# Embedding projection of the first 512 tokens between the feed-forward loop and the gates, its result held in SBUF

## The chip, the cores and the metric

The kernel runs on one core of a Trainium2 chip. The metric is the device time of one execution in microseconds (us); a run is one execution, and the median of several runs is compared. The engines are called by their names here and by short forms in the rows: TensorE (PE; its weight loads PEld), VectorE (DVE), ScalarE (ACT), GpSimd (POOL) and SyncE (SP), whose queue issues most of the transfers. Each engine works its own list of instructions in order, and semaphores tie the lists together.

## The reference

One layer of a hybrid block on 1024 tokens of width 1024, all in float32. The part that matters here is its end:

```python
x = x + jnp.square(jax.nn.relu(rmsnorm(x, g_ffn) @ w_ff1)) @ w_ff2
gate = jax.nn.sigmoid(rmsnorm(x, g_ple) @ w_ple_gate)     # 1024 x 1024
x = x + gate * (p @ w_ple_proj)                           # p: 1024 x 256
return rmsnorm(x, g_final)
```

Ahead of it stand an input projection, a recurrent branch, windowed attention and an output projection, which the change doesn't touch except in ScalarE's queue.

## The kernel before, in words

Everything lies transposed: `xT` holds the residual with features on the partitions (8 tiles of 128) and the 1024 tokens along them. A matrix product in float32 accuracy is made of three passes: each operand is split into a rounded high part and a remainder, `hi` and `lo`, and `passes` issues hi*hi, hi*lo and lo*hi into the same PSUM bank. Of the weights ScalarE makes the high part from `stage` (`high`), GpSimd the low part (`low`); of the activations ScalarE makes the high part (`split_high`), VectorE the low part (`split_low`). Weights come in pieces of 128x2048, each as two halves through four places of `stage`, loaded by the SP queue as GpSimd frees them; split pieces lie in two slots of `w_hi` and `w_lo`.

The feed-forward loop has 16 blocks. In its last block VectorE adds each finished group to `xT` (`add_ff`), and for the first 512 tokens (half 0) ScalarE and VectorE split the result at once as the operand of the gates. `ple_high` on ScalarE makes high part and square of each tile; GpSimd adds the squares up through a ring of two (`sums`, `add_square`), and TensorE sums over partitions by a product with ones (`sum_rows`); ScalarE takes the root (`root`), VectorE the reciprocal (`invert`).

Then come the gates in three parts of 512, 256 and 256 tokens. Gate group q (8 for each part) is `gate`: 24 matmuls into bank q % 2, started when the group two before has been read by VectorE (`gate_scale`, semaphore `gate_scaled`). After each pair of gate groups TensorE runs two groups of `project`, 6 matmuls each, the embedding projection p @ w_ple_proj, into banks 2 and 3. VectorE multiplies the sigmoid by the projection and adds it to `xT` (`gate_add`); ScalarE makes the sigmoids and squares for the last norm; GpSimd adds these and makes the low part of the next gate piece. The projection weight comes as piece 1 among the gate pieces, through `stage`, ScalarE and GpSimd like the others, while the loop ends. VectorE splits the 8 tiles of half 1 (tokens 512 to 1023) between its scaling of gate 0 and that of gate 1, and writes scaled output tiles (`out_tile`) between the gates of parts 1 and 2. The operand p is loaded by a transfer from ScalarE's queue before the loop and split in block 0.

PSUM has 8 banks of 512 columns. In the loop banks 0 to 3 belong to the first product, 4 to 7 to the second.

The lines that the prediction speaks of: L451 to L453 are the three passes, L499 the sum over partitions, L1029 a low split, L1034 a reciprocal, L1338 the scaling of a gate, L1346 the multiply with the projection, L1348 the addition to `xT`, L359 GpSimd's low part of a weight half, L730 ScalarE's high part, L744 and L752 the high split and the square.

Of the kernel before, what the change touches and what calls it, by code (L numbers as in the profile page):

```python
# [13 lines left out]
P = 128  # L14
# [74 lines left out]
def build(nc, x, p, vectors, gates_w, w_in, w_out, w_ff1, w_ff2, w_ple_gate, w_ple_proj, alibi, out):  # L89
    ctx = ExitStack()  # L90
    with ctx:
# [55 lines left out]
        pw_lo = at("pw_lo", Q + 8 * KB, [P, PIECE], F32R)  # L147
        gt = at("gt", G, [P, 2, HALF])
# [27 lines left out]
        vec_in, gatew_in, bias_in, p_in = sem("vec_in"), sem("gatew_in"), sem("bias_in"), sem("p_in")  # L176
        first_w_in, first_x_in, last_done = sem("first_w_in"), sem("first_x_in"), sem("last_done")
# [41 lines left out]
        def slot(n):  # L219

            return (n - (n > GATE_FIRST)) % 2
# [56 lines left out]
        def _(sp):  # L278
# [42 lines left out]
            for i in range(1 + GATE_PIECES * len(PARTS)):  # L321

                if i == 1:
                    load_piece(GATE_FIRST + i, w_ple_proj, 0)
                else:
                    load_piece(GATE_FIRST + i, w_ple_gate, (0 if i == 0 else i - 1) % GATE_PIECES)
# [18 lines left out]
        def _(pool):  # L345
# [7 lines left out]
            def low(s, dst=None):  # L353

                n = s // 2
                pool.wait_ge(w_high, s + 1)
                o = (s % 2) * HP
                lo, hi = (w_lo[:, slot(n), o:o + HP], w_hi[:, slot(n), o:o + HP]) if dst is None else dst
                pool.tensor_tensor(lo, stage[:, s % STAGES, :], hi, ALU.subtract).then_inc(w_split, 1)  # L359
# [64 lines left out]
            s0 = 2 * (GATE_FIRST + 1)  # L424
            for s in (s0, s0 + 1):
                o = (s % 2) * HP
                low(s, (pw_lo[:, o:o + HP], pw_hi[:, o:o + HP]))
            low(s0 + 2)
            low(s0 + 3)
            sums(SS_PLE + 1, sq2, acc2)  # L430
            for q in range(len(PARTS) * KD):
                if q >= 2:
                    add_square(pool, SS_FIN + (q - 2) // KD, (q - 2) % KD, sq2, acc2)
                if q % 2 == 1 and q // 2 + 2 < GATE_PIECES * len(PARTS):
                    low(2 * (GATE_FIRST + 3 + q // 2))
                    low(2 * (GATE_FIRST + 3 + q // 2) + 1)
# [11 lines left out]
        def _(pe):  # L448
# [220 lines left out]
            def gate(part, i, m):  # L669

                n = GATE_FIRST + (0 if part == 0 and i == 0 else 1 + i + GATE_PIECES * part)
# [13 lines left out]
            def project(part, m):  # L685

                q, tok, width = KD * part + m, tokens(part), PARTS[part][1]
                if q == 0:
                    pe.wait_ge(w_split, 2 * (GATE_FIRST + 1) + 2)
                if m == 0 and part < 2:  # L690
                    pe.wait_ge(pp_ready, 2 * part + 2)
                if q >= 2:
                    pe.wait_ge(x_gated, 2 * (q - 2) + 1)
                for k in range(2):
                    c = k * D + m * P
                    last = passes(bank[2 + q % 2][:, 0:width], pw_hi[:, c:c + P], pw_lo[:, c:c + P],
                                  pT_hi[:, k, tok], pT_lo[:, k, tok], k == 0, k == 1)
                last.then_inc(ple_done, 1)

            for part in range(len(PARTS)):  # L700
# [739 lines left out]
```

## Time and profile before

| what | value |
|---|---|
| runs, median of 3 | 1176.55 us (1175.78 to 1176.6) |
| span of the profiled execution, first to last instruction | 1174.1 us |
| TensorE busy in it | 1120.6 us (95%) |
| VectorE, ScalarE, GpSimd busy | 692.3, 363.6, 394.9 us |
| mean granted clock of TensorE | 0.985 |

The runs are timed whole; the profile gives for its own execution only the span, which leaves out what lies before the first and after the last instruction. TensorE's busy time is modelled: a matmul's row is longer than the distance to the next one, because they overlap. So its pace is read from the distance of starts, and its losses from gaps.

### The profile page before, as it was taken

How to read it: one execution, taken by the hardware profiler on the slowest of the kernel's cores; microseconds unless marked ns; L12 is line 12 of the kernel's file. 1: busy time of each engine (PE TensorE's matmuls, PEld its weight loads, DVE VectorE, ACT ScalarE, POOL GpSimd, SP SyncE). 2: the span in 40 equal slices, each digit the busy share in tenths (PEclk: the TensorE clock that was granted, in tenths of full speed). 3: DMA queues.
4: the chain of work that ended last, by engine and by line, in shares of the span. 5: the costliest groups of instructions: out<-in, count | busy, mean ns of one | idle time of the engine just before them, and what ended most of it. 6: DMA issues, size and time to landing. Idle time of an engine off the chain costs nothing.

```text
span 1174.1 us, 13976 instructions
## 1 busy us (share of the span) xinstructions
PE 1120.6 (95%) x5196; PEld 922.6 (79%) x5196; DVE 692.3 (59%) x869; ACT 363.6 (31%) x597; POOL 394.9 (34%) x207
## 2 busy tenths in 40 slices
PE   7999899899989999999999999999999999989996
PEld 5777688677768888888888888888888888867995
DVE  6966848767996445445444444444444434586677
ACT  8544554345532211211111111111111111445445
POOL 2633252330481311311311212212213113376874
PEclk9999999899989999999999999999999999989998
DMA  7211102110221111111211201211211211122243
GB/s 269 73 36 36 36 1 81 37 37 1 72 72 36 52 56 36 55 52 36 63 44 36 71 36 36 71 36 36 71 36 41 66 36 53 54 72 72 99 153 109
DMA packets 22481, 69.43 MB, mean 59 GB/s; under 512 B 2352, under 2 KB 4400, under 8 KB 22448
## 3 DMA queue, kind: packets, MB, share of 16 engines
q1 hardware_dynamic: 22176, 67.95, 17.1%
q10 hardware_dynamic: 272, 1.05, 0.2%
q8 instruction: 20, 0.33, 0.1%
q14 instruction: 13, 0.11, 0.0%
HBM read 64.79 MB, written 4.19 MB: 59 GB/s over the span
## 4 chain that ended last, share of the span: by engine, by line
PE 84%; DVE 10%; issue 3%; ACT 1%; DMA 1%; SPq 0%; DVEq 0%
PE bank L451 27%; PE bank L452 27%; PE bank L453 27%; DVE h_lo L1029 4%; DVE xT L1257 1%; DVE r_mix L1034 1%; PE bank L541 1%; DVE scaled L1255 1%; PE bank L569 1%; DMA stage<-in_w_in 1%; PE bank L555 1%; DVE o_ring L1354 1%; PE bank L499 1%; DVE acc L272 0%; DVE xT L1305 0%
## 5 line engine op out<-in xcount | busy, mean ns | idle before, releaser
L451 PE MATMUL bank<-h_hi,w_hi 128*128 128x512 f32 (+1 forms) x1056 | 407.6, 386 | 25.3 <-DVE h_lo L1029 17.5
L452 PE MATMUL bank<-h_lo,w_hi 128*128 128x512 f32 (+1 forms) x1056 | 400.4, 379 | 0.0
L453 PE MATMUL bank<-h_hi,w_lo 128*128 128x512 f32 (+1 forms) x1056 | 400.3, 379 | 0.0
L421 POOL TENSOR_TENSOR w_lo<-stage,w_hi 128x1024 fp32r<-128x1024 f32 x64 | 152.6, 2405 | 524.4 <-ACT w_hi L927 524.4
L1305 DVE TENSOR_TENSOR xT<-bank,xT 128x512 f32<-128x512 f32 x256 | 176.2, 690 | 142.7 <-PE bank L453 142.4
L451 PEld LDWEIGHTS bank<-h_hi,w_hi 128*128 128x128 f32 x1056 | 200.7, 190 | 72.7 <-issue 10.2
L452 PEld LDWEIGHTS bank<-h_lo,w_hi 128*128 128x128 f32 x1056 | 200.8, 190 | 37.3 <-issue 1.7
L453 PEld LDWEIGHTS bank<-h_hi,w_lo 128*128 128x128 f32 x1056 | 200.3, 190 | 37.4
L451 PE MATMUL bank<-u_hi,w_hi 128*128 128x512 f32 x512 | 199.2, 389 | 0.0
L452 PE MATMUL bank<-u_lo,w_hi 128*128 128x512 f32 x512 | 199.2, 389 | 0.0
L453 PE MATMUL bank<-u_hi,w_lo 128*128 128x512 f32 x512 | 199.2, 389 | 0.0
L1290 DVE SCALAR_TENSOR_TENSOR relu<-bank,r_ffn 128x512 f32<-128x512 f32 x64 | 44.2, 691 | 213.4 <-PE bank L453 212.9
L927 ACT ACTIVATE w_hi<-stage 128x1024 fp32r<-128x1024 f32 x64 | 64.0, 1048 | 286.9 <-DVE xT L1305 286.9
L359 POOL TENSOR_TENSOR w_lo<-stage,w_hi 128x1024 fp32r<-128x1024 f32 x45 | 120.7, 2702 | 86.9 <-ACT w_hi L730 86.9
L938 ACT ACTIVATE u_hi<-relu 128x512 fp32r<-128x512 f32 x64 | 40.5, 633 | 279.4 <-DVE relu L1290 279.4
L451 PEld LDWEIGHTS bank<-u_hi,w_hi 128*128 128x128 f32 x512 | 96.1, 188 | 19.9
L452 PEld LDWEIGHTS bank<-u_lo,w_hi 128*128 128x128 f32 x512 | 96.1, 188 | 19.9
L453 PEld LDWEIGHTS bank<-u_hi,w_lo 128*128 128x128 f32 x512 | 96.1, 188 | 19.9
L272 POOL TENSOR_TENSOR acc<-acc,sq 128x512 f32<-128x512 f32 (+1 forms) x60 | 77.8, 1297 | 53.3 <-ACT sq L752 39.0
L1029 DVE SCALAR_TENSOR_TENSOR h_lo<-xT,vec,h_hi 128x512 fp32r<-128x512 f32 x48 | 62.6, 1325 | 3.7 <-ACT h_hi L744 3.5
L1294 DVE TENSOR_TENSOR usq<-relu 128x512 f32<-128x512 f32 x64 | 50.1, 783 | 2.2
L730 ACT ACTIVATE w_hi<-stage 128x1024 fp32r<-128x1024 f32 x45 | 44.9, 1046 | 6.1 <-PE bank L453 6.1
(141 smaller groups left out, 845.6 us busy)
## 6 DMA issues: line engine op xcount, KB each, us to landing
stage<-in_w_ff SPq DMA_DIRECT2D x64, 512.0 KB, 3.3
stage<-in_w_ple_gate SPq DMA_DIRECT2D x24, 512.0 KB, 3.3
stage<-in_w_in SPq DMA_DIRECT2D x13, 512.0 KB, 3.3
stage<-in_w_out SPq DMA_DIRECT2D x8, 512.0 KB, 3.5
xT<-in_x SPq DMA_DIRECT2D x7, 512.0 KB, 9.4
out_x<-o_ring SPq DMA_DIRECT2D x4, 512.0 KB, 4.0
out_x<-o_ring SPq DMA_DIRECT2D x7, 256.0 KB, 2.2
pT<-in_p ACTq DMA_DIRECT2D x1, 1024.0 KB, 7.7
```

Source lines behind the costliest of these rows:

```text
L272: eng.tensor_tensor(dst, dst, src, ALU.add).then_inc(sq_used, 1)
L359: pool.tensor_tensor(lo, stage[:, s % STAGES, :], hi, ALU.subtract).then_inc(w_split, 1)
L421: pool.tensor_tensor(w_lo[:, n0 % 2, o:o + HP], stage[:, s0 % STAGES, :], w_hi[:, n0 % 2, o:o + HP], ALU.subtract).then_inc(w_split, 1)
L451: pe.matmul(o, whi, hh, start=first, stop=False)
L452: pe.matmul(o, whi, hl, start=False, stop=False)
L453: return pe.matmul(o, wlo, hh, start=False, stop=last)
L730: act.activation(hi, stage[:, s % STAGES, :], ACT.Copy).then_inc(w_high, 1)
L927: act.activation(w_hi[:, n0 % 2, o:o + HP], stage[:, s0 % STAGES, :], ACT.Copy).then_inc(w_high, 1)
L1029: dve.scalar_tensor_tensor(out=o, in0=src, scalar=scale, in1=hi, op0=ALU.mult, op1=ALU.subtract).then_inc(h_ready, 1)
L1290: dve.scalar_tensor_tensor(out=relu[:, j % 2, :], in0=bank[j][:, :], scalar=0.0, in1=r_ffn[:, half(hf)], op0=ALU.max, op1=ALU.mult).then_i ...
L1294: dve.tensor_tensor(usq[:, j % 2, :], relu[:, j % 2, :], relu[:, j % 2, :], ALU.mult).then_inc(u_sq, 1)
L1305: dve.tensor_tensor(dst, bank[4 + q % 4][:, :], dst, ALU.add).then_inc(y_added, 1)
```

## The change

The projection weight no longer passes through `stage` and GpSimd. Two transfers from ScalarE's queue, behind that of p, bring it raw into SBUF (`pw_raw`); in block 0 ScalarE makes its high part and VectorE its low part, in place. The projection of part 0 (8 groups) runs right after the loop, ahead of the first gate, through banks 0 to 3; ScalarE copies each group to `kept` in SBUF (`keep`), in space that the loop has left, and `gate_add` of part 0 reads `kept` instead of a bank. Gate 0 and 1 wait for the copies that free their banks. The projections of parts 1 and 2 stay where they were. Around it ScalarE's order changes: the copies alternate with high splits and squares of half 1, and the root for half 0 stands behind six of these. VectorE splits six tiles of half 1 ahead of the reciprocal and two behind its scaling of gate 0.

```diff
+        pw_raw = at("pw_raw", Q + 8 * KB, [P, PIECE])
+        kept = at("kept", Y, [P, KD, HALF])
 # GpSimd
             sums(SS_PLE, sq2, acc2)
-            s0 = 2 * (GATE_FIRST + 1)
-            for s in (s0, s0 + 1):
-                o = (s % 2) * HP
-                low(s, (pw_lo[:, o:o + HP], pw_hi[:, o:o + HP]))
-            low(s0 + 2)
-            low(s0 + 3)
+            low(2 * (GATE_FIRST + 1))
+            low(2 * (GATE_FIRST + 1) + 1)
             sums(SS_PLE + 1, sq2, acc2)
 # TensorE, gate
                 if q >= 2:
                     pe.wait_ge(gate_scaled, q - 1)
+                else:
+                    pe.wait_ge(pp_kept, 4 + q + 1)
 # TensorE, project
-                if q >= 2:
-                    pe.wait_ge(x_gated, 2 * (q - 2) + 1)
+                if part == 0:
+                    o = bank[q % 4]
+                    if q >= 4:
+                        pe.wait_ge(pp_kept, q - 3)
+                else:
+                    o = bank[2 + q % 2]
+                    if q < KD + 2:
+                        pe.wait_ge(pp_kept, q - 1)
+                    else:
+                        pe.wait_ge(x_gated, 2 * (q - 2) + 1)
...
+            for m in range(KD):
+                project(0, m)
+            pe.wait_ge(y_added, 4 + 16 * FF_BLOCKS)
+            sum_rows(SS_PLE, acc2, 4)
             for part in range(len(PARTS)):
                 for i in range(GATE_PIECES):
                     for m in range(2):
                         gate(part, i, m)
-                        if part == 0 and i == 0 and m == 0:
-                            pe.wait_ge(y_added, 4 + 16 * FF_BLOCKS)
-                            sum_rows(SS_PLE, acc2, 4)
-                    for m in range(2):
-                        project(part, 2 * i + m)
+                    if part >= 1:
+                        for m in range(2):
+                            project(part, 2 * i + m)
 # ScalarE
             act.dma_start(pT[:, :, :], p.rearrange("(k q) t -> q k t", q=P)).then_inc(p_in, 16)
+            act.wait_ge(h_ready, H_FFN)
+            for h in range(2):
+                act.dma_start(pw_raw[:, h * HP:(h + 1) * HP], w_ple_proj[0, h]).then_inc(pw_in, 16)
...
+            act.wait_ge(pw_in, 32)
+            for h in range(2):
+                o = slice(h * HP, (h + 1) * HP)
+                act.activation(pw_hi[:, o], pw_raw[:, o], ACT.Copy).then_inc(pw_high, 1)
...
+            def keep(m):
+                act.wait_ge(ple_done, m + 1)
+                act.activation(kept[:, m, :], bank[m % 4][:, :], ACT.Copy).then_inc(pp_kept, 1)
...
-            ple_high(0)
-            project_high()
+            for k in range(KD):
+                ple_high(k, 0)
+            keep(0)
+            keep(1)
             act.wait_ge(ff2_done, 16 * FF_BLOCKS)
-            gate_high(GATE_FIRST + 2)
+            gate_high(GATE_FIRST + 1)
+            for k in range(6):
+                keep(2 + k)
+                ple_high(k, 1)
             root(SS_PLE, 4, r_mix, D)
-            ple_high(1)
+            for k in range(6, KD):
+                ple_high(k, 1)
 # VectorE
+            for h in range(2):
+                o = slice(h * HP, (h + 1) * HP)
+                dve.wait_ge(pw_high, h + 1)
+                dve.tensor_tensor(pw_lo[:, o], pw_raw[:, o], pw_hi[:, o], ALU.subtract).then_inc(pw_ready, 1)
...
+            for i in range(6):
+                split_low(H_PLE + KD + i, xT[:, i, half(1)], v_ple[:, i:i + 1], i, 1)
             invert(SS_PLE, r_mix)
...
-                dve.wait_ge(ple_done, q + 1)
-                dve.tensor_tensor(g, bank[2 + q % 2][:, 0:width], g, ALU.mult).then_inc(x_gated, 1)
+                if q < KD:
+                    dve.wait_ge(pp_kept, q + 1)
+                    projected = kept[:, q, :]
+                else:
+                    dve.wait_ge(ple_done, q + 1)
+                    projected = bank[2 + q % 2][:, 0:width]
+                dve.tensor_tensor(g, projected, g, ALU.mult).then_inc(x_gated, 1)
```

On ScalarE, behind the last high split and square of half 0 (`h_hi` and `sq`), the list before goes on with the projection weight, the next gate piece (`w_hi`) and the root (`r_mix`):

```order
L752 ACTIVATE sq_89<-xT 128x512 [waits sq_used]
L730 ACTIVATE pw_hi<-stage 128x1024 [waits stage_in0]
L730 ACTIVATE pw_hi<-stage 128x1024 [waits stage_in1]
L730 ACTIVATE w_hi<-stage 128x1024 [waits stage_in2,ff2_done]
L730 ACTIVATE w_hi<-stage 128x1024 [waits stage_in3]
L758 ACTIVATE r_mix<-bank,eps 128x512 [waits ss_done]
L744 ACTIVATE h_hi<-xT,vec 128x512 [waits y_added]
L752 ACTIVATE sq_89<-xT 128x512 [waits sq_used]
```

The same place in the changed list, whose line numbers are its own; `ple_done` counts projection groups:

```order
L758 ACTIVATE sq_91<-xT 128x512 [waits sq_used]
L971 ACTIVATE kept<-bank 128x512 [waits ple_done] x2
L736 ACTIVATE w_hi<-stage 128x1024 [waits stage_in0,ff2_done]
L736 ACTIVATE w_hi<-stage 128x1024 [waits stage_in1]
L971 ACTIVATE kept<-bank 128x512 [waits ple_done]
L750 ACTIVATE h_hi<-xT,vec 128x512 [waits y_added]
L758 ACTIVATE sq_91<-xT 128x512 [waits sq_used]
L971 ACTIVATE kept<-bank 128x512 [waits ple_done]
L750 ACTIVATE h_hi<-xT,vec 128x512 [waits y_added]
L758 ACTIVATE sq_91<-xT 128x512 [waits sq_used]
```

The projection weight is gone from here, eight copies have come, and the root has moved behind six rounds of copy, split and square.

On VectorE, from the last addition of the loop to the first two gates, before:

```order
L1305 TENSOR_TENSOR xT<-bank,xT 128x512 [waits ff2_done]
L1029 SCALAR_TENSOR_TENSOR h_lo<-xT,vec,h_hi 128x512 [waits h_high]
L1034 RECIPROCAL r_mix<-r_mix 128x512 [waits rms_done]
L1338 TENSOR_TENSOR gt<-bank,r_mix 128x512 [waits gate_done,dve_chain]
L1029 SCALAR_TENSOR_TENSOR h_lo<-xT,vec,h_hi 128x512 [waits h_high] x8
L1338 TENSOR_TENSOR gt<-bank,r_mix 128x512 [waits gate_done]
L1346 TENSOR_TENSOR gt<-bank,gt 128x512 [waits ple_done,gate_sig]
L1348 TENSOR_TENSOR xT<-xT,gt 128x512 [waits x_gated]
```

And in the changed list:

```order
L1322 TENSOR_TENSOR xT<-bank,xT 128x512 [waits ff2_done]
L1046 SCALAR_TENSOR_TENSOR h_lo<-xT,vec,h_hi 128x512 [waits h_high] x7
L1051 RECIPROCAL r_mix<-r_mix 128x512 [waits rms_done]
L1361 TENSOR_TENSOR gt<-bank,r_mix 128x512 [waits gate_done,dve_chain]
L1046 SCALAR_TENSOR_TENSOR h_lo<-xT,vec,h_hi 128x512 [waits h_high] x2
L1361 TENSOR_TENSOR gt<-bank,r_mix 128x512 [waits gate_done]
L1374 TENSOR_TENSOR gt<-kept,gt 128x512 [waits pp_kept,gate_sig]
L1376 TENSOR_TENSOR xT<-xT,gt 128x512 [waits x_gated]
```

Six low splits of half 1 have moved ahead of the reciprocal, two stay between the scalings of gate 0 and gate 1, and the multiply has `kept` in place of a bank.

## Rows read from the trace of the kernel before

**Rows 1.** The page: span, and the chain that ended last, by engine.
```profile
span 1174.1 us, 13976 instructions
...
PE 84%; DVE 10%; issue 3%; ACT 1%; DMA 1%; SPq 0%; DVEq 0%
```

**Rows 2.** Timeline of TensorE, 1034 to 1139: start, duration, [idle before <- releaser].
```profile
1034.27 0.39 PE L451 MATMUL bank<-h_hi,w_hi 128*128 128x512 f32 x1
...
1040.33 0.50 PE L451 MATMUL bank<-h_hi,w_hi 128*128 128x512 f32 x1 [1.79 <-DVE h_lo L1029]
...
1043.10 0.80 PE L451 MATMUL bank<-h_hi,w_hi 128*128 128x512 f32 x1 [1.81 <-DVE h_lo L1029]
...
1055.80 0.39 PE L451 MATMUL bank<-h_hi,w_hi 128*128 128x512 f32 x1
...
1061.01 0.39 PE L453 MATMUL bank<-h_hi,w_lo 128*128 128x512 f32 x1
...
1063.31 0.50 PE L451 MATMUL bank<-h_hi,w_hi 128*128 128x512 f32 x1 [1.91 <-DVE gt L1338]
...
1071.60 1.02 PE L499 MATMUL bank<-acc,ones 128*128 128x512 f32 x2
...
1099.71 0.28 PE L451 MATMUL bank<-h_hi,w_hi 128*128 128x256 f32 x1
...
1106.90 0.28 PE L451 MATMUL bank<-h_hi,w_hi 128*128 128x256 f32 x1
...
1138.97 0.38 PE L451 MATMUL bank<-h_hi,w_hi 128*128 128x256 f32 x1 [2.26 <-DVE gt L1338]
```

**Rows 3.** Windows, TensorE: stretch, length, busy (instructions), granted clock, DMA share, GB/s.
```profile
1043.10:1049.00 5.90, 5.90 (x12) 0.50 0.26 89
1138.90:1142.00 3.10, 3.03 (x25) 1.00 0.94 246
```

**Rows 4.** Timeline of ScalarE, 1034 to 1049.
```profile
1034.47 2.01 ACT L730 ACTIVATE w_hi<-stage 128x1024 fp32r<-128x1024 f32 x2 [4.00 <-PE bank L453]
1046.50 0.69 ACT L758 ACTIVATE r_mix<-bank,eps 128x512 f32<-128x512 f32 x1 [10.01 <-PE bank L499]
1047.08 0.71 ACT L744 ACTIVATE h_hi<-xT,vec 128x512 fp32r<-128x512 f32 x1
...
1048.21 0.71 ACT L744 ACTIVATE h_hi<-xT,vec 128x512 fp32r<-128x512 f32 x1
```

**Rows 5.** Timeline of VectorE, 1047 to 1104.
```profile
1047.22 3.35 DVE L1034 RECIPROCAL r_mix<-r_mix 128x512 f32<-128x512 f32 x1 [4.17 <-ACT r_mix L758]
...
1051.21 11.44 DVE L1029 SCALAR_TENSOR_TENSOR h_lo<-xT,vec,h_hi 128x512 fp32r<-128x512 f32 x8
...
1083.59 0.69 DVE L1338 TENSOR_TENSOR gt<-bank,r_mix 128x512 f32<-128x512 f32 x1 [4.75 <-PE bank L453]
1085.02 0.69 DVE L1346 TENSOR_TENSOR gt<-bank,gt 128x512 f32<-128x512 f32 x1 [0.74 <-ACT gt L977]
...
1097.19 0.69 DVE L1338 TENSOR_TENSOR gt<-bank,r_mix 128x512 f32<-128x512 f32 x1 [3.01 <-PE bank L453]
1098.62 0.69 DVE L1346 TENSOR_TENSOR gt<-bank,gt 128x512 f32<-128x512 f32 x1 [0.74 <-ACT gt L977]
...
1103.72 0.41 DVE L1338 TENSOR_TENSOR gt<-bank,r_mix 128x256 f32<-128x256 f32 x1
```

**Rows 6.** The tiles `gt`, 1050 to 1104: count, duration in ns, least/median/most.
```profile
L1346 DVE TENSOR_TENSOR gt<-bank,gt x8: 673/681/692, 1063.2 to 1100.9; 128x512 f32<-128x512 f32 x8
L1348 DVE TENSOR_TENSOR xT<-xT,gt x8: 692/1905/2674, 1063.9 to 1101.6; 128x512 f32<-128x512 f32 x8
```

**Rows 7.** Timeline of GpSimd: the weight halves of gate 10's piece.
```profile
1100.40 5.66 POOL L359 TENSOR_TENSOR w_lo<-stage,w_hi 128x1024 fp32r<-128x1024 f32 x2
```

**Rows 8.** DMA issues: size, us to landing. Timeline of VectorE: block 1's first group.
```profile
pT<-in_p ACTq DMA_DIRECT2D x1, 1024.0 KB, 7.7
...
387.12 0.69 DVE L1290 SCALAR_TENSOR_TENSOR relu<-bank,r_ffn 128x512 f32<-128x512 f32 x1 [4.15 <-PE bank L453]
```

More of the change, by code:

```diff
@@ L219, in slot @@
         def slot(n):
-            return (n - (n > GATE_FIRST)) % 2
+            return n % 2
         def main_bank(g):
@@ L320, in _ @@
                                  ).then_inc(stage_in[s0 % STAGES], 16)
[L321 to L326, printed above, removed]
+            for i in range(GATE_PIECES * len(PARTS)):
+                load_piece(GATE_FIRST + i, w_ple_gate, i % GATE_PIECES)
             out_tiles = out.rearrange("(k p) t -> p k t", p=P)
@@ L351, in _, with low @@
                                base=0, pattern=[[-1, P]], channel_multiplier=1).then_inc(consts, 1)
-            def low(s, dst=None):
+            def low(s):
                 n = s // 2
@@ L669, in gate @@
             def gate(part, i, m):
-                n = GATE_FIRST + (0 if part == 0 and i == 0 else 1 + i + GATE_PIECES * part)
+                n = GATE_FIRST + i + GATE_PIECES * part
                 q, tok, width = KD * part + 2 * i + m, tokens(part), PARTS[part][1]
@@ L723, in _, with high @@
         def _(act):
-            def high(s, dst=None):
+            def high(s):
                 n = s // 2
@@ L946, in _, with ple_high @@
                 act.activation(pT_hi[:, k, half(hf)], pT[:, k, half(hf)], ACT.Copy).then_inc(pp_high, 1)
+            act.wait_ge(pw_in, 32)
+            for h in range(2):
+                o = slice(h * HP, (h + 1) * HP)
+                act.activation(pw_hi[:, o], pw_raw[:, o], ACT.Copy).then_inc(pw_high, 1)
             with act.Fori(1, FF_BLOCKS) as b:
                 ff_block(b, False)
[L951 to L960 removed]
+            def ple_high(k, hf):
+                act.wait_ge(y_added, 4 + 16 * (FF_BLOCKS - 1) + KD * hf + k + 1)
+                split_high(H_PLE + KD * hf + k, xT[:, k, half(hf)], v_ple[:, k:k + 1], k, hf)
+                square(SQ_BY[SS_PLE + hf] - 8 + k, sq2, xT[:, k, half(hf)])
+            def keep(m):
+                act.wait_ge(ple_done, m + 1)
+                act.activation(kept[:, m, :], bank[m % 4][:, :], ACT.Copy).then_inc(pp_kept, 1)
             def gate_high(n):
@@ L1361, in _ @@
                 if q == 0:
-                    for i in range(KD):
+                    for i in range(6, KD):
                         split_low(H_PLE + KD + i, xT[:, i, half(1)], v_ple[:, i:i + 1], i, 1)
```

24 lines of the change are left out of this document (8 added, 16 removed).

## Prediction

> **What bounds the kernel now.** I read the page first: the span is 1174.1 us, and in the chain that ended last TensorE holds 84% and VectorE 10% [rows 1]. So a change pays only where TensorE stands still, and the timeline of TensorE from the end of the feed-forward loop onward is the view that counts. The last feed-forward matmul is followed at 1034.27 by gate group 0 with no gap. Its contraction tiles 6 and 7 then wait 1.79 and 1.81 us for VectorE's low halves, and gate group 3 waits 1.91 us for VectorE's scaling of group 1 [rows 2]. In between, the stretch 1043.1 to 1049.0 shows a granted clock of 0.50, the 1.2 GHz level, after those two gaps [rows 3]. From group 3 on there is no further gap until 1138.97 (2.26 us, behind output tiles on VectorE) [rows 2].
>
> What would TensorE need from 1034.27 to 1106.90, where the second gate pair of part 1 begins? In gate group 2 the 24 matmuls start 0.2265 us apart (23 steps from 1055.80 to 1061.01) [rows 2]. Part 0 has 8 gate groups of 24 and 8 projections of 6: 240 x 0.2265 = 54.4. Two row sums at 1.0 (the row at 1071.60) are 2.0. The first pair of part 1 took 1106.90 - 1099.71 = 7.2 [rows 2]. Together 63.6, while 72.6 passed: **9.0 us are lost**, 5.5 of them in the three gaps, the rest at the low clock and in restarts. That is all that this change can win before 1106.90.
>
> **Moved to the front.** The eight projections of part 0 (48 matmuls, 10.9 us) now stand between the loop and gate 0, on operands that are ready since block 0. They don't need the residual, so VectorE gets 10.9 us more before gate 0 asks for its eighth low half; before, that half was late by 3.6 us in two steps. I count both gaps and the low clock behind them as gone. The eighth half comes earlier besides: the two low splits of the projection weight leave GpSimd's queue there.
>
> **New waits on ScalarE, counted from 1034.27.** A copy of a bank to `kept` I price as the nearest ScalarE row with a bank as input, 0.69 [rows 4]. Projections 4 to 7 reuse banks 0 to 3 and need copies 0 to 3. Copies 0 and 1 end by about 1037.7; the high split of two weight halves takes 2.0 [rows 4], to 1039.7; then a copy alternates with a split and a square, 1.13 together (1047.08 to 1048.21) [rows 4]: copy 2 ends at 1040.4, copy 3 at 1042.2. Each waits at the head of ScalarE's queue for its projection, which by then is done. Projection 7 would start at 1034.27 + 7 x 1.36 = 1043.8: hidden, with 1.6 us to spare. Gate 0 (after the sum, 1046.1) needs copy 4: about 1044. Gate 1 (1051.6) needs copy 5, which stands behind a square that waits until GpSimd has finished two weight halves and one addition; I put that at 1046. The chance of a stall here is low, but whatever lengthens it falls on the next item.
>
> **The tight one: scale 0.** The root for half 0 now stands behind six rounds of copy, split and square, and VectorE's reciprocal behind six low splits. After copy 5 the rounds run at GpSimd's pace; the eight splits after scale 0 now take 11.44, 1.43 each, beside the same additions [rows 5]. So the sixth round ends near 1046 + 3 x 1.43 = 1050.3, the root near 1051.2, the sixth split near 1052, the reciprocal (3.35 [rows 5]) at 1055.4 and scale 0 at 1056.1. Gate 2 needs it at 1034.27 + 10.9 + 1.0 + 10.9 = 1057.1. It is hidden by 1 us. Scale 1 then follows after two splits instead of eight, near 1059.7 at the latest, and gate 3 wants it at 1062.5: the gap of 1.91 goes.
>
> **What becomes the next limit: VectorE in part 0.** Gates now follow at 10.9 us a pair instead of 13.6. VectorE's chain from scale 5 to scale 8 took 1083.59 to 1103.72, 20.1 us, of which 3.01 + 0.74 + 0.74 were waits [rows 5]; the two short ones end with ScalarE and projections that now are long done. Pure work up to the end of scale 8 is 16.05. Without loss gate 5 ends at 1079.8, scale 5 starts at 1080.0, and gate 10, which reuses the bank of gate 8, is due at 1106.90 - 9.0 = 1097.9: 17.9 us later. So the wait there is 16.05 + M - 17.9, where M is what four multiplies become slower by.
>
> They do become slower. Until now the multiply read a PSUM bank and took 0.67 to 0.69 in all eight pieces of part 0; the addition behind it, with both inputs in SBUF, took 0.69 at the least, 1.9 in the median and up to 2.67 [rows 6], in stretches in which GpSimd works. `kept` is in SBUF, so the multiply joins the second kind. Four multiplies that go from 0.69 to the median of the additions are M = 4.9; the least is 0, the most 4 x 2.0 = 8. GpSimd has only four instructions per pair (two weight halves, two additions), and the first multiply of a pair comes ahead of most of them: I take M = 3.6, three of the four stretched. **The wait at gate 10 is 1.75**, the bounds are 0 and 6.2.
>
> Here the Trainium skill has a rule that speaks against the change: the page "SBUF — State Buffer", section "SBUF: two separate sides", says that VectorE instructions with two SBUF inputs and GpSimd instructions take one port pair as an exclusive lock, for a whole instruction each. By that rule a multiply can stand for a whole weight half of GpSimd before its own work; at worst M goes to 8 and the time to that of the third rival, 1175.1, against 1170.2 by the rows. The stretched additions of this trace agree with it; no row here shows such a multiply.
>
> **Weights in time.** From scale 7 (1097.19) to the end of GpSimd's second half for gate 10 (1100.40 + 5.66) passed 8.9 us [rows 5, 7]. Gate 7 now ends at 1090.7; with stretched multiplies ahead of it on VectorE I put scale 7 at 1091.6, so that half lands at 1100.5. Gate 10 needs it after 12 of its matmuls, 7.2 / 60 = 0.12 each, 1.44 us after its start: 1101.1 with the wait above. Covered; without that wait the weights themselves would cost about 0.5.
>
> **Given back later.** Before 1138.97 TensorE waited 2.26 us because VectorE had output tiles in its queue [rows 2]. TensorE now comes there further ahead of VectorE than before; I charge half of the 1.75, 0.9, bounds 0 and 3.
>
> **The other edits at nothing.** Two more weight transfers follow the 1 MB transfer of p, which landed in 7.7 us [rows 8], tens of microseconds ahead of use; their wait on ScalarE is for splits of the attention stage that by then are made. In block 0, VectorE gets two splits of 128x1024, at twice the 0.69 of a 512-wide one 2.8 us: it stood idle for 4.15 us there [rows 8]. Uncovered they would delay the first hidden group by up to 2.8, and what that feeds is asked for only three gate-sized groups (16 us) later. ScalarE's two high splits (2.0) fall in its wait for the end of block 0. The SP queue loses the projection's two loads between gate pieces; its loads there wait for GpSimd, not TensorE for them.
>
> **Sum.** 9.0 - 1.75 - 0.9 = 6.35 us. The span of 1174.1 becomes 1167.75. The median of the runs, 1176.55, stands 2.45 above the span of the profiled execution, whose own time the runs don't list apart, and I keep that distance: 1170.2.
>
> **Rivals.** What this measurement can tell from no change is about 0.2%, 2.4 us, so "same" is 1174.2 to 1178.9.
> - Second: the multiplies don't stretch, or fall between GpSimd's instructions. For it: the first multiply of a pair comes early. The weights then limit gate 10, loss 0.5: gain 8.5, less 0.4 at 1138.97: 1168.4.
> - Third: every multiply takes as long as the longest addition (2.67), M = 8, VectorE bound by GpSimd, wait 6.2 at gate 10, and 1.4 more at the output tiles. Against it: GpSimd's few instructions per pair. Gain 1.4: 1175.1, no change.
> - Fourth, slower: VectorE-paced gates leave TensorE a gap of 2 us at each pair from gate 8 on, and the granted clock falls as after 1038 to 1043. Place: parts 1 and 2. Price: twelve matmuls, two of them the sum's, took 5.9 us there [rows 3]; ten at the pace above and a sum take 3.3, so 2.6 an episode. It decides from four such episodes on: 1170.2 + 10.4 = 1180.6. Against it: behind the single gap of 2.26 the granted clock is 1.00 [rows 3].
> - Fifth: the change doesn't do what it says, because scale 0 slips. Past 1057.1 each microsecond of it costs one; by 6 it gives back all, 1176.5.
>
> **Chances.** Forecast 0.55 (own range 1168.9 to 1172.5), second 0.22, third 0.11, fourth 0.05, fifth 0.07. A half of the third ends on the faster side of 1174.2 if M falls short of 8. Faster 0.55 + 0.22 + 0.05 = 0.82; same 0.06 + 0.07 = 0.13; slower 0.05. The range leaves out the fourth, the fifth and most of the third above, and below only what exceeds the 9.0: 1167.4 to 1173.9.
>
> **What would show it.** Right: TensorE without a gap from the loop to gate 9, granted clock 1.00 from 1034 to 1055, one gap of 1 to 2.5 us at gate 10 behind scale 8, multiplies of 1.2 to 2.2 us in part 0, scale 0 done about 1 us ahead of gate 2. Wrong: a gap at gate 2 (the root chain), multiplies at 0.69 (second), gaps at every pair (third, fourth), or a gap among the projections, where ScalarE's copies would be late.

## Result and the profile after the change

The changed kernel takes 1166.68 us (median of four runs, 1165.75 to 1167.83) against 1176.16 for the kernel before beside it: a ratio of 0.991, interval 0.9894 to 0.9927, so 9.5 us faster. The forecast was 1170.2 with a range of 1167.4 to 1173.9: the sign is right, the gain is half as large again as the 6.35 us of the sum, and the time lies 0.7 us below the range.

The page of the changed kernel, span and chain, to be held against [rows 1]:

```profile
span 1164.0 us, 13984 instructions
...
PE 88%; DVE 6%; issue 3%; ACT 1%; DMA 1%; POOL 0%; SPq 0%; DVEq 0%; ACTq 0%
```

VectorE's part of the chain fell from 10% to 6%: TensorE waits for it in fewer places. The places are in the timeline of TensorE from the end of the loop on (start, duration, in brackets the idle time before and what ended it), which answers to [rows 2]:

```profile
1031.65 0.39 PE L447 MATMUL bank<-u_hi,w_lo 128*128 128x512 f32 x1
1031.87 0.39 PE L445 MATMUL bank<-pT_hi,pw_hi 128*128 128x512 f32 x1
...
1042.76 1.02 PE L493 MATMUL bank<-acc,ones 128*128 128x512 f32 x2
1043.21 0.80 PE L445 MATMUL bank<-h_hi,w_hi 128*128 128x512 f32 x1
...
1054.54 0.39 PE L445 MATMUL bank<-h_hi,w_hi 128*128 128x512 f32 x1
...
1095.28 0.28 PE L445 MATMUL bank<-h_hi,w_hi 128*128 128x256 f32 x1
...
1097.31 0.38 PE L445 MATMUL bank<-h_hi,w_hi 128*128 128x256 f32 x1 [0.43 <-POOL w_lo L357]
...
1128.02 0.38 PE L445 MATMUL bank<-h_hi,w_hi 128*128 128x256 f32 x1 [2.27 <-DVE gt L1361]
...
1153.56 0.70 PE L722 MATMUL bank<-acc,ones 128*128 128x256 f32 x2 [1.78 <-POOL acc L274]
```

The eight projections run from 1031.87 to the row sum at 1042.76, gate 2 starts at 1054.54, gate 10 at 1095.28, and up to there no row has an idle time. The three gaps of [rows 2] inside part 0 are gone. Gate 10 starts 63.4 us behind the first matmul after the loop, where it was 72.6: 9.2 us. At its thirteenth matmul it waits 0.43 us for GpSimd's low weight half, not for VectorE. The gap of 2.27 ahead of gate 18 is as long as before. The windows of TensorE show the clock (stretch, length, busy, granted clock):

```profile
1040.00:1050.00 10.00, 10.00 (x43) 1.00 0.30 102
1050.00:1060.00 10.00, 10.00 (x46) 1.00 0.00 0
...
1120.00:1130.00 10.00, 7.73 (x61) 0.94 0.41 122
1130.00:1140.00 10.00, 10.00 (x76) 0.89 0.45 168
```

The half-speed stretch of [rows 3] is gone. A new one follows the gap at 1128, where the kernel before kept 1.00 in that execution [rows 3]. The tiles `gt` answer to [rows 6] (count, least, median and most ns):

```profile
L1376 DVE TENSOR_TENSOR xT<-xT,gt x24: 424/694/2773, 1056.3 to 1152.4; 128x256 f32<-128x256 f32 x16, 128x512 f32<-128x512 f32 x8
...
L1374 DVE TENSOR_TENSOR gt<-kept,gt x8: 680/683/685, 1055.6 to 1090.2; 128x512 f32<-128x512 f32 x8
```

All eight multiplies with `kept` took 0.68 us, as they did from a bank. The stretch that the prediction charged for isn't there. Why shows in VectorE and GpSimd side by side, behind gate 5. Timeline of VectorE:

```profile
1077.41 0.69 DVE L1361 TENSOR_TENSOR gt<-bank,r_mix 128x512 f32<-128x512 f32 x1 [4.75 <-PE bank L447]
1078.02 0.68 DVE L1374 TENSOR_TENSOR gt<-kept,gt 128x512 f32<-128x512 f32 x1
1078.73 0.69 DVE L1376 TENSOR_TENSOR xT<-xT,gt 128x512 f32<-128x512 f32 x1
1079.34 0.69 DVE L1374 TENSOR_TENSOR gt<-kept,gt 128x512 f32<-128x512 f32 x1
1080.06 1.68 DVE L1376 TENSOR_TENSOR xT<-xT,gt 128x512 f32<-128x512 f32 x1
```

Timeline of GpSimd in the same stretch:

```profile
1074.53 1.29 POOL L274 TENSOR_TENSOR acc<-acc,sq 128x512 f32<-128x512 f32 x1
1079.36 1.82 POOL L274 TENSOR_TENSOR acc<-acc,sq 128x512 f32<-128x512 f32 x1 [3.54 <-ACT sq L758]
1081.15 5.21 POOL L357 TENSOR_TENSOR w_lo<-stage,w_hi 128x1024 fp32r<-128x1024 f32 x2
```

The second multiply starts at 1079.34, GpSimd's addition 0.02 us later, and it is the addition that takes 1.82 where 1.29 is its time alone; VectorE's own addition then waits for that one (1.68). This suggests that multiply and GpSimd do stand in each other's way, but that the multiply was first. Two runs below test it.

### The profile page after: what moved, and what is told of

Read it like the earlier page. It is cut to its first block, busy times and chain, and to the rows that moved or that the text cites. A ratio compares the mean times of both kernels' runs of the same rounds, so it can differ in the third digit from the quotient of the medians.

```text
span 1164.0 us, 13984 instructions
## 1 busy us (share of the span) xinstructions
PE 1117.9 (96%) x5196; PEld 921.8 (79%) x5196; DVE 688.1 (59%) x871; ACT 367.5 (32%) x605; POOL 390.4 (34%) x205
## 4 chain that ended last, share of the span: by engine, by line
PE 88%; DVE 6%; issue 3%; ACT 1%; DMA 1%; POOL 0%; SPq 0%; DVEq 0%; ACTq 0%
PE bank L445 29%; PE bank L446 28%; PE bank L447 28%; DVE h_lo L1046 2%; DVE xT L1274 1%; PE bank L535 1%; DVE r_mix L1051 1%; DVE scaled L1272 1%; PE bank L563 1%; PE bank L549 1%; DMA stage<-in_w_in 1%; PE bank L493 1%; DVE acc L274 0%; DVE o_ring L1382 0%; ACT h_hi L750 0%
## 5 line engine op out<-in xcount | busy, mean ns | idle before, releaser
L936 ACT ACTIVATE w_hi<-stage 128x1024 fp32r<-128x1024 f32 x64 | 64.0, 1048 | 285.0 <-DVE xT L1322 285.0
L1046 DVE SCALAR_TENSOR_TENSOR h_lo<-xT,vec,h_hi 128x512 fp32r<-128x512 f32 x48 | 56.5, 1193 | 9.1 <-ACT h_hi L750 9.0
L758 ACT ACTIVATE sq<-xT 128x512 f32<-128x512 f32 (+1 forms) x72 | 41.4, 576 | 17.7 <-POOL acc L272 8.7
```

What stands on the lines that cost most here:

```text
L758: act.activation(dst, src, ACT.Square).then_inc(sq_done, 1)
L936: act.activation(w_hi[:, n0 % 2, o:o + HP], stage[:, s0 % STAGES, :], ACT.Copy).then_inc(w_high, 1)
L1046: dve.scalar_tensor_tensor(out=o, in0=src, scalar=scale, in1=hi, op0=ALU.mult, op1=ALU.subtract).then_inc(h_ready, 1)
```

## The experiments

Runs of one program here scatter by some 7 us (the kernel before 1175.2 to 1182.7), mostly ahead of the loop's end. So beside each ratio stands the **tail**: span less the start of the loop's last matmul. In three profiles of the changed kernel it is 132.35, 132.38 and 132.42; in three of the kernel before 140.05 (the profile of the prediction), 142.31 and 140.94.

**r_before and r_before2**, the kernel before, unchanged.

> The kernel before, once more, for a second profile. In the two profiles so far the changed kernel left the feed-forward loop 2.4 us earlier (1031.87 against 1034.27), and 1.6 us of that were there at 213 us, before the first changed instruction runs (about 295 us). Theory 'scatter': executions differ by that much in the first 300 us whatever the kernel; then this profile's loop end lies anywhere between 1031 and 1035, and the distance of loop end from 300 us on is the same as before within 0.2 us. Rival 'the change': the early loads and splits save time ahead of the loop's end; then this profile ends the loop at 1034.3 again (within 0.4 us).

> The kernel before, a third profile. The gap of 2.10 to 2.11 us near 307 us (two profiles of before) is 1.48 to 1.50 in all four profiles of kernels with the early weight loads. If that is the change's (ScalarE spends 0.95 us on the two loads, its first square for the feed-forward norm and GpSimd's sums behind it start later, and VectorE's fourth addition is clear of them, 0.69 for 1.83), it is 2.1 here too. All else ahead of the loop's end should scatter: first matmul anywhere between 6.4 and 8.2, first matmul to that gap's end 299.8 or more.

Measured 1182.69 and 1176.05 us, one run each. The loop ended at 1038.8, later than either theory had it, and at 1033.6, where the profile of the prediction has 1034.27: most of the 2.4 us by which the changed kernel was ahead there is scatter. From the gap near 307 us to the loop's last matmul all six profiles of the two kernels took 727.3 to 727.8, so the scatter lies ahead of that gap. But the gap near 307 us was 2.10 and 2.11 again, where the changed kernel has 1.50. The gap at gate 3, 1.91 in [rows 2], was 3.23 and 2.22: the profile on which the sum was made had the shortest tail of the three, 1.05 under their mean of 141.1.

**r_after and r_after2**, the changed kernel, unchanged.

> The changed kernel, once more. Scatter: the loop's end may lie up to 2 us from the 1031.87 of its first profile. The change: 1031.9 within 0.4 us. In both: multiplies with the kept tiles at 0.68, a wait near 0.4 us for the weights at gate 10, and a gap of 2.3 us ahead of gate 18. Open is whether the granted clock falls behind that gap again (0.68 to 0.73 in the first profile, 1.00 in that of the kernel before). Time 1166.7, ratio 0.991.

> The changed kernel again, beside the versions below. The two profiles so far took 132.35 and 132.38 us from the last matmul of the feed-forward loop to the end: 132.4 again within 0.3 if the granted clock falls behind the gap of 2.27 us ahead of gate 18 as in both, near 131 if it doesn't (it stayed at 1.00 there in one of three profiles of the kernel before).

Measured 1167.62 and 1167.74 us, ratios 0.9913 (0.9895 to 0.9932) and 0.9916 (0.99 to 0.9932). The same waits to 0.03 us: 0.41 and 0.44 at gate 10, 2.27 and 2.29 at gate 18, and the clock fell behind that gap each time. Behind the loop the two kernels differ by 141.1 - 132.4 = 8.7 us.

**loads_later** issues the two early loads 30 us later:

```
             act.dma_start(pT[:, :, :], p.rearrange("(k q) t -> q k t", q=P)).then_inc(p_in, 16)
-            act.wait_ge(h_ready, H_FFN)
-            for h in range(2):
-                act.dma_start(pw_raw[:, h * HP:(h + 1) * HP], w_ple_proj[0, h]).then_inc(pw_in, 16)
...
+            act.wait_ge(h_ready, H_FFN)
+            for h in range(2):
+                act.dma_start(pw_raw[:, h * HP:(h + 1) * HP], w_ple_proj[0, h]).then_inc(pw_in, 16)
 
             def ff_high(b, i):
```

> The changed kernel with the two early loads of the projection weight issued by ScalarE only behind the squares and splits for the feed-forward norm (about 30 us later, still ahead of use). Theory 'shifted sums': the gap near 305 us, 1.50 in every kernel with the early loads and 2.10 to 2.11 in three profiles of the kernel before, is 2.1 again, with VectorE's fourth addition of the attention projection at 1.8 in place of 0.69. Rival 'something else': it stays at 1.5. Time: 0.6 us more than the changed kernel by the first, which its scatter of 1 to 2 us can hide; the gap decides.

Measured 1168.8 us, ratio 0.9919 (0.99 to 0.9939). The first theory holds. VectorE's fourth addition in the changed kernel, and GpSimd's sums beside it:

```profile
297.51 0.69 DVE L1274 TENSOR_TENSOR xT<-xT,scaled 128x512 f32<-128x512 f32 x1
...
297.74 4.48 POOL L274 TENSOR_TENSOR acc<-acc,sq 128x512 f32<-128x512 f32 x3 [0.40 <-ACT sq L758]
```

The gap of TensorE behind it:

```profile
304.16 0.50 PE L445 MATMUL bank<-h_hi,w_hi 128*128 128x512 f32 x1 [1.50 <-DVE xT L1274]
```

The same in loads_later:

```profile
300.84 1.83 DVE L1275 TENSOR_TENSOR xT<-xT,scaled 128x512 f32<-128x512 f32 x1
...
300.83 4.44 POOL L274 TENSOR_TENSOR acc<-acc,sq 128x512 f32<-128x512 f32 x3
```

And its gap:

```profile
308.10 0.50 PE L445 MATMUL bank<-h_hi,w_hi 128*128 128x512 f32 x1 [2.11 <-DVE xT L1275]
```

ScalarE's 0.95 us of issuing makes its first square later (1.55 us behind the root's start, 0.58 without the loads), GpSimd starts its sums later, and VectorE's addition starts 0.23 us ahead of them; without the early loads GpSimd is first by 0.01 us and the addition takes 1.83. The loads, counted at nothing, gain 0.6 us in that gap; the runs scatter too much to show it.

**weights_first** makes GpSimd busy while VectorE multiplies, in part 0:

```
             for q in range(len(PARTS) * KD):
+                if q % 2 == 1 and q < KD:
+                    low(2 * (GATE_FIRST + 2 + q // 2))
+                    low(2 * (GATE_FIRST + 2 + q // 2) + 1)
                 if q >= 2:
                     add_square(pool, SS_FIN + (q - 2) // KD, (q - 2) % KD, sq2, acc2)
-                if q % 2 == 1 and q // 2 + 2 < GATE_PIECES * len(PARTS):
+                if q % 2 == 1 and q >= KD and q // 2 + 2 < GATE_PIECES * len(PARTS):
...
             for q in range(len(PARTS) * KD):
+                if q % 2 == 1 and q < KD:
+                    act.wait_ge(gate_done, q + 1)
+                    gate_high(GATE_FIRST + 2 + q // 2)
                 sigmoid(q)
```

> The changed kernel; behind the odd gates of the first 512 tokens ScalarE makes the high weight halves ahead of its sigmoid, and GpSimd the low halves ahead of the square it was to add, so that GpSimd works while VectorE multiplies with kept tiles. Theory 'order' (multiply and GpSimd contend, but in the changed kernel VectorE starts first and GpSimd's addition takes 1.82 for 1.29): some multiplies now take 1.2 to 2.7 us in place of 0.68, scale 5 to scale 8 takes 3 to 4 us more than 15.1 less its wait of 2.56, so 15.5 to 16.5; the wait at gate 10 for the weights (0.41) goes, at most 1 us for scale 8 comes. Rival 'no contention': every multiply stays at 0.68. Time within 1 us of the changed kernel in both.

Measured 1172.18 us, ratio 0.9953 (0.9937 to 0.9968), tail 135.87: 3.5 us lost. From its tiles (count, least, median and most ns):

```profile
L1380 DVE TENSOR_TENSOR gt<-kept,gt x8: 681/1480/2883, 1058.4 to 1096.8; 128x512 f32<-128x512 f32 x8
```

Timeline of its VectorE:

```profile
1069.11 0.68 DVE L1380 TENSOR_TENSOR gt<-kept,gt 128x512 f32<-128x512 f32 x1
1069.82 2.78 DVE L1382 TENSOR_TENSOR xT<-xT,gt 128x512 f32<-128x512 f32 x1
1072.53 2.88 DVE L1380 TENSOR_TENSOR gt<-kept,gt 128x512 f32<-128x512 f32 x1
...
1084.77 2.69 DVE L1380 TENSOR_TENSOR gt<-kept,gt 128x512 f32<-128x512 f32 x1 [2.47 <-ACT gt L997]
```

Its GpSimd beside the first three rows, two weight halves in one row:

```profile
1069.64 5.23 POOL L357 TENSOR_TENSOR w_lo<-stage,w_hi 128x1024 fp32r<-128x1024 f32 x2 [1.67 <-ACT w_hi L739]
```

Timeline of its TensorE, gate 8:

```profile
1093.20 0.38 PE L448 MATMUL bank<-h_hi,w_hi 128*128 128x256 f32 x1 [2.08 <-DVE gt L1367]
```

The same instruction on the same tiles now takes up to 2.88 us, when GpSimd is at a weight half: "no contention" is refuted. The wait at gate 10 went, as expected, though TensorE also came there 4.1 us later. The time, expected within 1 us of the changed kernel, I had wrong. The sigmoid behind the two high halves is late as well (waits of 2.47 and 0.53 on VectorE), and scale 6, behind a stretched multiply and the reciprocal, now holds up gate 8 by 2.08 us.

**bank5** copies only tiles 0 to 2; tiles 3 to 7 stay in banks (HOLD gives the bank of each tile, in TensorE's order):

```
+HOLD = {0: 0, 1: 1, 3: 2, 4: 3, 2: 4, 5: 5, 6: 6, 7: 7}
...
-                    o = bank[q % 4]
+                    o = bank[HOLD[q]]
...
-                if q < KD:
+                if q < 3:
...
+                elif q < KD:
+                    dve.wait_ge(ple_done, HOLD_AT[q])
+                    projected = bank[HOLD[q]][:, :]
```

> The changed kernel with the projections of tiles 3 to 7 left in five PSUM banks until they are multiplied; only tiles 0 to 2 are copied to SBUF. Theory 'order': behind pairs 4/5 and 6/7 GpSimd's addition of a square takes 1.29 to 1.35 where it took 1.82 to 1.83, and the second weight half for gate 10 is 0.5 sooner: its wait of 0.41 goes. Rival 'no contention': these additions stay at 1.82. In both ScalarE has five copies less (0.59 each), so the root for half 0 comes up to 2.4 us sooner and scale 0 ends 2 us or more ahead of gate 2. Time 0.4 to 0.8 less than the changed kernel, by 'order'.

Measured 1167.08 us, ratio 0.9912 (0.9893 to 0.9932), tail 131.81, 0.57 less. GpSimd's additions behind gates 5 and 7:

```profile
1081.61 1.29 POOL L276 TENSOR_TENSOR acc<-acc,sq 128x512 f32<-128x512 f32 x1 [4.08 <-ACT sq L757]
...
1092.49 1.30 POOL L276 TENSOR_TENSOR acc<-acc,sq 128x512 f32<-128x512 f32 x1 [2.49 <-ACT sq L757]
```

1.29 and 1.30 for 1.82 and 1.83, and no wait at gate 10. So reading `kept` from SBUF costs GpSimd 0.5 us a pair, and that was what the weights for gate 10 lacked.

**late_root** puts the root and the reciprocal of half 0 behind all eight splits:

```
             for k in range(6):
                 keep(2 + k)
                 ple_high(k, 1)
-            root(SS_PLE, 4, r_mix, D)
             for k in range(6, KD):
                 ple_high(k, 1)
+            root(SS_PLE, 4, r_mix, D)
...
-            for i in range(6):
+            for i in range(KD):
                 split_low(H_PLE + KD + i, xT[:, i, half(1)], v_ple[:, i:i + 1], i, 1)
```

> The changed kernel with the root for the first 512 tokens behind all eight rounds of ScalarE and VectorE's reciprocal behind all eight low splits. The prediction had scale 0 hidden by 1 us; in the changed kernel's profile it ends at 1053.72 and gate 2 starts at 1054.54, 0.8 later. Theory 'tight by 0.8': the root moves from 1048.1 to about 1051.5, scale 0 to about 1056.3 and gate 2 waits 1.5 to 2.2, perhaps with a stretch of low clock behind it: time 1.5 to 4 more than the changed kernel. Rival 'not tight': something else had set gate 2's start, no gap.

Measured 1172.48 us, ratio 0.9952 (0.9934 to 0.9969), tail 136.72: 4.3 more, a little over the upper end. VectorE's scale 0 in the changed kernel:

```profile
1053.03 0.69 DVE L1361 TENSOR_TENSOR gt<-bank,r_mix 128x512 f32<-128x512 f32 x1
```

In late_root, the reciprocal, and scales 0 and 1 behind it:

```profile
1054.61 3.34 DVE L1051 RECIPROCAL r_mix<-r_mix 128x512 f32<-128x512 f32 x1
1057.98 1.29 DVE L1361 TENSOR_TENSOR gt<-bank,r_mix 128x512 f32<-128x512 f32 x2
```

TensorE's gate 2:

```profile
1058.73 0.67 PE L445 MATMUL bank<-h_hi,w_hi 128*128 128x512 f32 x1 [2.49 <-DVE gt L1361]
```

Scale 0 starts 24.8 us behind the loop's last matmul, 21.4 in the changed kernel: 3.4 later, of which 0.8 was slack, and the gap is 2.49. The rest of the 4.3 goes with a granted clock of 0.95 and 0.88 in 1050 to 1070, where the changed kernel has 1.00.

**early_split and early_split2** leave the projections and the order of ScalarE and VectorE as they were before and only split the projection weight early:

```
-                low(s, (pw_lo[:, o:o + HP], pw_hi[:, o:o + HP]))
...
-                    pe.wait_ge(w_split, 2 * (GATE_FIRST + 1) + 2)
+                    pe.wait_ge(pw_ready, 2)
...
+                act.activation(pw_hi[:, o], pw_raw[:, o], ACT.Copy).then_inc(pw_high, 1)
...
-            project_high()
...
+                dve.tensor_tensor(pw_lo[:, o], pw_raw[:, o], pw_hi[:, o], ALU.subtract).then_inc(pw_ready, 1)
```

> The kernel before, with the projection weight loaded and split in the loop's first block and the two low splits gone from GpSimd's queue; projections stay behind their gate pairs and ScalarE and VectorE keep their old order. Theory 'two halves': the two gaps of 1.79 and 1.81 us inside gate 0 go, since the low halves of the first 512 tokens no longer stand beside GpSimd's splits (0.74 each, the eighth about 2.6 us behind the loop's end, wanted 4.8 us behind it). The gap at gate 3 stays and grows from 1.91 to 3 to 4, since TensorE gets there sooner by the low-clock stretch of 1.9 us that goes: gain 3.6 to 5, time 1171.5 to 1173. Rival 'all of it is the split': gate 3 waits no longer either, gain 8 or more, time 1168. Rival 'all of it is the move': gaps in gate 0 stay, gain under 1.

> early_split, a second profile. Gap at gate 3 of 3.1 to 3.2 again. If the low clock behind it (0.87 and 0.79 in 1050 to 1070) comes in each execution, from the loop's last matmul to the end is 137 again; if only in some, it can be near 133.6 here.

Measured 1170.43 us, ratio 0.9932 (0.9911 to 0.9953), and 1172.02 in the single run; tails 137.02 and 136.85. TensorE's one gap in part 0 of early_split:

```profile
1058.38 0.80 PE L445 MATMUL bank<-h_hi,w_hi 128*128 128x512 f32 x1 [3.17 <-DVE gt L1337]
```

Windows of its TensorE around it:

```profile
1050.00:1060.00 10.00, 6.83 (x27) 0.87 0.00 0
1060.00:1070.00 10.00, 10.00 (x37) 0.79 0.29 105
```

Both gaps inside gate 0 are gone without the move. VectorE's low splits show why. The sixth of half 0 in the kernel before, and GpSimd's low halves of the projection weight:

```profile
1035.21 2.30 DVE L1029 SCALAR_TENSOR_TENSOR h_lo<-xT,vec,h_hi 128x512 fp32r<-128x512 f32 x1
...
1031.29 5.66 POOL L359 TENSOR_TENSOR pw_lo<-stage,pw_hi 128x1024 fp32r<-128x1024 f32 x2
```

The sixth in early_split, where GpSimd stands idle:

```profile
1034.48 0.73 DVE L1024 SCALAR_TENSOR_TENSOR h_lo<-xT,vec,h_hi 128x512 fp32r<-128x512 f32 x1
```

The gap at gate 3 grew to 3.17 as the first theory had it; the low clock came back behind it, in both profiles. Gate 10 starts 69.6 and 69.5 us behind the first matmul after the loop, where the kernel before has 72.6 and the changed one 63.4: up to there the early split alone is worth 3.1 of the 9.2. By the tails it is 141.1 - 136.9 = 4.2 of the 8.7. By the medians of the runs it is more, 7.2 (1177.58 to 1170.43) of 10.0 (1177.58 to 1167.62 for r_after). The median fell below my 1171.5 to 1173, and the two profiled runs (1173.68 and 1172.02) lie above it. Perhaps the low clock behind gate 3 doesn't come in the faster runs; no profile shows one, so how much of the gain is the early split's stays open between these figures.

**split_scale** adds one change of order on VectorE and still moves no projection:

```
                 gate_scale(q)
-                if q == 0:
-                    for i in range(KD):
+                if q == 1:
+                    for i in range(4):
                         split_low(H_PLE + KD + i, xT[:, i, half(1)], v_ple[:, i:i + 1], i, 1)
...
                     gate_add(q)
+                if q == 3:
+                    for i in range(4, KD):
+                        split_low(H_PLE + KD + i, xT[:, i, half(1)], v_ple[:, i:i + 1], i, 1)
```

> early_split, and VectorE scales gate 1 ahead of the eight low splits of the second 512 tokens (four behind scale 1, four behind the additions of tiles 2 and 3), where early_split has all eight between scale 0 and scale 1. Projections stay behind their gate pairs, nothing is held in SBUF. Theory 'order is enough': the gap at gate 3 (3.17) and the low clock behind it go, gates 4 to 9 follow without one; from the loop's last matmul to the end 130.5 to 132.5, time 1167 to 1168.5, as fast as the changed kernel. Rival 'the move is needed': a gap of 2 or more comes back at gate 4 or gate 8, time 1170 or more.

Measured 1168.66 us, ratio 0.9912 (0.9894 to 0.993), tail 130.84. No wait in TensorE's rows from the loop to gate 18. VectorE's scales 0 and 1 and the first four splits:

```profile
1047.10 0.69 DVE L1337 TENSOR_TENSOR gt<-bank,r_mix 128x512 f32<-128x512 f32 x1
1048.47 0.69 DVE L1337 TENSOR_TENSOR gt<-bank,r_mix 128x512 f32<-128x512 f32 x1 [0.69 <-PE bank L447]
1049.08 6.76 DVE L1024 SCALAR_TENSOR_TENSOR h_lo<-xT,vec,h_hi 128x512 fp32r<-128x512 f32 x4
```

Its TensorE at the start of gate 10:

```profile
1099.89 0.28 PE L445 MATMUL bank<-h_hi,w_hi 128*128 128x256 f32 x1
```

That is 63.4 us behind the first matmul after the loop, as in the changed kernel. Order was enough: the early split and a better place for eight splits that nobody needs before gate 8 are as fast as the changed kernel, with no copies.

**out_spread, spread_bank5, split_spread** take the gap ahead of gate 18:

```
-OUT_AT = {14: ((0, 0), (1, 0)), 15: ((2, 0), (3, 0)), 16: ((4, 0),), 17: ((5, 0),), 18: ((6, 0),), 19: ((7, 0),),
+OUT_AT = {14: ((0, 0), (1, 0)), 15: ((2, 0),), 16: ((3, 0),), 17: ((4, 0),), 18: ((5, 0),), 19: ((6, 0),), 20: ((7, 0),),
```

> The changed kernel with one output tile less behind gate 15 on VectorE, the later ones moved down by one place. In the changed kernel's profile the two tiles there took 5.73 us for two beside GpSimd's weight halves, scale 16 came at 1127.56 and gate 18 waited 2.27 us for it; behind that gap the clock was 0.68 to 0.73 and the next stretch 1.5 us longer. Theory: with one tile scale 16 comes near 1124.9, before gate 18 wants it (1125.6): gap and clock episode go, gain 2.3 to 3.8, time 1163 to 1164.5. Rival: GpSimd stretches the next tile instead and scale 17 is late, a gap of about 2 at gate 19, no gain.

> Both out_spread and bank5. No wait at gate 10 (0.41 gone) and none at gate 18; gate 22's wait for weights (1.01 in out_spread) stays, perhaps longer by the 0.4 that TensorE is earlier. From the loop's last matmul to the end 130.04 less 0.4: 129.6; time 1 to 3 us less than the changed kernel.

> split_scale with the output tiles of out_spread: no gap at gate 18 and no low clock behind it; from the loop's last matmul to the end 128.5 to 130.5 if gate 22 waits about 1 us for its weights as in out_spread. Time 1164 to 1166.5, as spread_bank5 (1166.6) or less.

Measured: out_spread 1166.74, ratio 0.9906 (0.9885 to 0.9926), tail 130.04; spread_bank5 1166.62, ratio 0.9895 (0.9877 to 0.9913), tail 129.58; split_spread 1163.47, ratio 0.9872 (0.9853 to 0.9891), tail 129.41. In all three the gap at gate 18 and the low clock behind it are gone, and a wait of 1.0 us for weights comes at gate 22, of split_spread:

```profile
1146.52 0.39 PE L445 MATMUL bank<-h_hi,w_hi 128*128 128x256 f32 x1 [1.00 <-POOL w_lo L357]
```

out_spread's median, expected at 1163 to 1164.5, is hardly under the changed kernel's, though its tail is 2.3 shorter; its runs went from 1163.7 to 1170.4, and the profiled one is the fastest of them. split_spread is the fastest kernel of the study; its interval lies below those of both given kernels. That it beats spread_bank5 is not shown by the tails, 0.2 apart.

**all_three** is spread_bank5 with the highs and lows behind gates 17 and 19 ahead of sigmoid and square, as in weights_first:

```
+                if q in (17, 19):
+                    act.wait_ge(gate_done, q + 1)
+                    gate_high(GATE_FIRST + 2 + q // 2)
                 sigmoid(q)
```

> spread_bank5, and behind gates 17 and 19 ScalarE makes the next high halves ahead of its sigmoid, and GpSimd the low halves ahead of the square, since ScalarE had waited there for a scaling that stood behind an output tile on VectorE. Gate 22's wait for weights (1.01) goes if ScalarE's order made it; if it is GpSimd's share with VectorE's output tiles that made it, it stays. From the loop's last matmul to the end 128.5 by the first, 129.6 by the second. Risk: sigmoids 17 and 19 come 1 to 2 us later and scale 18 or the projections wait for their multiplies.

Measured 1170.98 us, ratio 0.9941 (0.9923 to 0.9958), tail 135.08. The wait at gate 22 for weights went: GpSimd's halves for it were done 110.1 us behind the loop's last matmul, 111.3 in spread_bank5, where TensorE wanted them at 110.35. So the order had made it; the edit changes GpSimd's order with ScalarE's, and ScalarE's alone was not tried. But the risk came true: 0.70 for a scaling in its place, 0.90 at a row sum, and 5.27 ahead of the last row sum (1.78 in the changed kernel), for which GpSimd's additions came late. It loses 5.5 us.

## Why the prediction was too high

**The step that failed** is "They do become slower", the term M of VectorE's chain. I took 3.6 us and a wait of 1.75 at gate 10; M was 0, and the wait 0.43, for weights. The mechanism was right and who pays was wrong. weights_first shows the multiply at 2.88 when a weight half is in flight. In the changed kernel GpSimd's queue is empty when the burst of multiply and addition begins, since its next work is a square of a tile two back, which ScalarE makes only after its sigmoid. VectorE starts first, GpSimd's addition pays 0.53, and VectorE's last addition of the pair pays 1.0 behind it; additions of that kind were stretched before, too [rows 6]. I wrote that the first multiply comes ahead of GpSimd, and then charged three of four all the same, from the median of the additions, each of which stands behind a multiply. The Trainium skill, page "SBUF — State Buffer", section "SBUF: two separate sides", says that whichever of the two starts first has the ports for the whole instruction; the 1.82 and the 2.88 agree with it. The prediction used it for what VectorE loses, and left out the half of it that says who loses. That was the second rival (0.5 lost to the weights; 0.43 measured). Its 1168.4 is nearer, and still high by the items below.

**Working on one profile.** The sum was made against a tail of 140.05; three profiles have a mean of 141.1, 1.0 us more. Half of it lies ahead of gate 10, which came 72.6, 72.6 and 74.1 us behind the first matmul after the loop: the gap of 2.22 at gate 3 cost nothing against that of 1.91, the one of 3.23, with a low clock around it, 1.4. The other half lies behind gate 18, where the clock fell in both later profiles and not in that of the prediction.

**The loads "at nothing"** gained 0.6 us, through ScalarE's order near 295 us, 740 us ahead of the place where the argument was made.

The balance of the profiles: 6.35 + 1.3 for the wait (1.75 - 0.43) = 7.65, and the tails of the two profiles differ by 140.05 - 132.35 = 7.7. With the 1.0 and the 0.6 it is 9.3; the medians gave 9.5, 9.96 and 9.83. What is left is within the scatter. So M, though it is the step that failed, is 1.3 of the 3.5 us by which the forecast was too high; another 0.4 is the kernel before, 1176.16 beside the changed one where the sum had 1176.55. The range's lower end was set at a gain of about 9.0 us, all that the one profile had to give; with the 1.0 and the 0.6 there was more to win than that.

**The 9.0 us** were right in size (9.2 up to gate 10) but not in their cause. "VectorE gets 10.9 us more" was not needed for the gaps inside gate 0: early_split loses them because the low splits no longer stand beside GpSimd's. What the move did was to give the root, reciprocal and scale 0 their time, and split_scale gets the same by order alone.

**The tight one** held: scale 0 ended at 1053.72, gate 2 began at 1054.54, hidden by 0.8 where I had 1.0; late_root shows that each microsecond past it counts. **Copies** took 0.58 to 0.60, not 0.69, and no projection waited. **Given back later**, 0.9, came out as 0.9 by luck. The gap at gate 18 did not grow; behind it the clock fell, 1.5 us more in the pair that follows (7.34 for 5.84), and 0.6 came back at the last row sum (1.78 for 2.38). In the two other profiles of the kernel before the clock fell as well, with 7.34 and 1.78: against those the change gave nothing back there. The **splits in block 0** took 1.2 and 3.4 us instead of 2.8 together, and were hidden.

Left open: why the granted clock falls behind the gap of 2.27 in some kernels and not in others. It did in three of three profiles of the changed kernel, in each of its four variants that keep the gap (loads_later, weights_first, bank5 and late_root: 0.83 in 1130 to 1140 each) and in two of three of the kernel before, with a gap of the same length; in both profiles of early_split and in split_scale it stayed at 1.00.

## What to carry to other kernels

When two engines contend for a port, write down which of them has work queued at that moment; the one that starts second pays, so a busy neighbour on average is not a price. Before work is moved to make time for a chain, look whether something in that chain's queue is not needed yet: here a new place for eight splits brought gate 10 as far forward (63.4 us) as the moved projections did. And take a second profile of the kernel before, if one is to be had, when a sum goes down to a microsecond.

## What the runs showed that I had not expected

- An instruction that only issues transfers can make the kernel faster: 0.95 us of issuing on ScalarE let one VectorE addition start ahead of GpSimd's (0.69 us for 1.83) and took 0.6 us off a gap of TensorE.
- Taking away a gap can be worth more than the gap: with out_spread 2.27 us of waiting went, and a stretch of low clock with it (1.00 for 0.94 and 0.89 in 1120 to 1140); the tail fell by 2.3 though 1.0 us of waiting came anew at gate 22. That is one profile; the median of its runs fell by 0.9. The window behind the place of the gap, in out_spread:

```profile
1130.00:1140.00 10.00, 10.00 (x82) 1.00 0.45 171
```
